# A two-layer hybrid decoder step: S5 gate projections placed between the last steps of the mLSTM head group

**Trace summary.** The page is one execution under the profiler, slowest core; times in us unless marked ns, Lnnn a source line. Parts: engine busy times, 40 slices in busy tenths (PEclk is TensorE's granted clock), DMA queues, the critical chain, the costliest instruction groups (busy, mean ns, idle before and its releaser), DMA issues.

```text
span 1166.1 us, 19435 instructions; the slowest of 8 cores (1157.4 to 1166.1 us)
## 1 busy us (share of the span) xinstructions
PE 897.6 (77%) x6964; PEld 442.5 (38%) x6964; DVE 659.6 (57%) x1329; ACT 475.0 (41%) x718; POOL 117.0 (10%) x164
## 2 busy tenths in 40 slices
PE   0266886777886789968999796788887879968992
PEld 0023442444443454323444353344443444423440
DVE  0255477866797731533573556976797732533564
ACT  0352133452544645654134124344543655554131
POOL 2000000006230001101000000005330001100000
PEclk9988896997999959989999998798998859989996
DMA  9943253300001245936967434320001245933264
GB/s 180 244 121 87 74 88 98 51 4 8 1 2 19 40 125 53 217 115 159 241 220 160 139 68 118 37 39 8 1 1 19 37 127 52 206 128 124 73 217 146
DMA packets 85693, 112.19 MB, mean 96 GB/s; under 512 B 10016, under 2 KB 55264, under 8 KB 84576
## 3 DMA queue, kind: packets, MB, share of 16 engines
q1 hardware_dynamic: 55344, 72.71, 20.9%
q0 software_dynamic: 30256, 38.24, 20.0%
HBM read 105.49 MB, written 26.91 MB: 114 GB/s over the span
## 4 chain that ended last, share of the span: by engine, by line
PE 57%; DVE 18%; issue 10%; ACT 9%; DMA 3%; SPq 2%; DVEq 1%; ACTq 0%
PE ps L685 23%; PE ps L1053 8%; PE ps L691 3%; DVE s_wch L1548 3%; PE ps L1029 3%; DVE s_F L1548 3%; PE ps L1009 3%; PE ps L710 2%; PE ps L900 2%; DMA s_bifs<-bifs 2%; SPq L2263 2%; PE ps L703 2%; ACT L1219 1%; DVE s_Cml L1556 1%; PE ps L987 1%
## 5 line engine op out<-in xcount | busy, mean ns | idle before, releaser
L685 PE MATMUL ps<-s_hnT,s_wch 128*128 128x512 bf16 x1536 | 393.9, 413 | 30.0 <-ACT s_qb L1224 14.3
L685 PEld LDWEIGHTS ps<-s_hnT,s_wch 128*128 128x128 bf16 x1536 | 153.1, 104 | 236.1 <-issue 98.6
L1219 ACT ACT_TABLE_LOAD x85 | 109.1, 1283 | 2.5 <-PEq L337 1.1
L1548 DVE TENSOR_TENSOR s_F<-ps,s_F 128x512 f32<-128x512 f32 x80 | 51.3, 686 | 103.2 <-ACT s_F L1449 63.1
L1053 PE MATMUL ps<-s_mix,s_wch 128*128 128x512 bf16 x384 | 94.9, 379 | 0.0
L691 PE MATMUL ps<-s_wch,s_hnT 128*128 128x260 bf16 (+1 forms) x512 | 65.9, 281 | 21.0 <-DVE s_F L1548 7.6
L691 PEld LDWEIGHTS ps<-s_wch,s_hnT 128*128 128x128 bf16 x512 | 49.0, 100 | 31.9 <-issue 22.5
L1224 ACT ACTIVATE s_F<-ps 128x512 f32<-128x512 f32 (+1 forms) x80 | 43.8, 603 | 30.7 <-PE ps L990 25.2
L1053 PEld LDWEIGHTS ps<-s_mix,s_wch 128*128 128x128 bf16 x384 | 37.4, 98 | 45.0 <-issue 1.1
L1548 DVE TENSOR_TENSOR s_ET<-ps,s_kf 128x512 bf16<-128x512 f32 x64 | 41.1, 684 | 21.9 <-PE ps L806 20.3
L2171 POOL DMA_DIRECT2D s_wch<-w_in x14 | 12.6, 901 | 387.0 <-PE ps L806 225.0
(11 more groups left out here) (310 smaller groups left out, 1442.7 us busy)
## 6 DMA issues: line engine op xcount, KB each, us to landing
s_wch<-w_in POOLq DMA_DIRECT2D x12, 1024.0 KB, 11.2
s_F<-c_rope SPq DMA_DIRECT2D x8, 1024.0 KB, 7.5
s_hnT<-xT SPq DMA_DIRECT2D x2, 2048.0 KB, 12.2
s_xb<-xT SPq DMA_DIRECT2D x2, 2048.0 KB, 20.4
s_F<-xT SPq DMA_DIRECT2D x2, 2048.0 KB, 25.9
s_mix<-xT SPq DMA_DIRECT2D x2, 2048.0 KB, 24.4
s_mix<-ck POOLq DMA_DIRECT2D x8, 512.0 KB, 7.0
s_F<-ck POOLq DMA_DIRECT2D x8, 512.0 KB, 9.0
```

The costliest lines, as they stand in the source:

```text
L685: ins = e.matmul(ps[:, :], lhsT=wb[:, kt, c0:c0 + 128], rhs=hnT[:, kt, ts(b)], start=(kt == 0), stop=(kt == 7))
L1219: e.preload_act_table_set(home)
L1548: return e.tensor_tensor(out=out, in0=a, in1=b, op=op)
```

**Old kernel.**

- median of 3 runs: 1163.69 us
- profiled execution, its own time: 1167.59 us
- its span (slowest core): 1166.1 us
- TensorE busy: 897.6 us (77%)
- VectorE busy: 659.6 us (57%)
- ScalarE busy: 475.0 us (41%), of it 109.1 in 85 table loads of 1283 ns
- mean granted TensorE clock, cores 0 to 7: 0.888 to 0.906
- chain that ended last: PE 57%, DVE 18%, issue 10%, ACT 9%, DMA 3%

**Computes.**

```python
(r_q, r_k, r_v, r_g, m_q, m_k, m_v, m_o, m_g, m_i, m_f,
 s_u, s_g, a_q, a_g) = jnp.split(jnp.einsum('btd,de->bte', hn, w_in), SPLIT_IDX, axis=-1)
...
mh, c_new, n_new, m_new = _mlstm(...)          # chunks of 128 tokens, one after another
mh = mh * jax.nn.sigmoid(heads(m_o, ML_HEADS))
ml_out = _head_norm(mh, ml_gn) * jax.nn.silu(m_g)
...
sy = jax.nn.gelu(sy)
sy = sy * jax.nn.sigmoid(jnp.einsum('btc,ce->bte', sy, s5_w_glu))
s5_out = sy * jax.nn.silu(s_g)                 # silu(s_g): the S5 gate
...
mix = jnp.concatenate([ret_out, ml_out, s5_out, xa_out], axis=-1)
y = x + jnp.einsum('bte,ed->btd', mix, w_out)
```

**Patch.** The four s5_gate steps move from behind x_fin of the last mLSTM block to between its last steps. Their output tiles are given out anew: block 0 to the gt tile, blocks 1 and 2 to kbuf, block 3 to the sq tiles; ScalarE waits for mLSTM's block 2 result before gate 0 and for block 3's before gate 3. The samples' sigmoid is computed as 0.5 * (1 + tanh(x / 2)), with the 0.5 in an existing VectorE multiplication and the 1 + in another.

```diff
-        yield from units[-1][0]
+        (xo, mean), (var, fin) = units[-1]
+        yield xo
+        yield "s5_gate", l, 0
+        yield mean
         yield "ms", l, 1
-        yield from units[-1][1]
-        for b in range(NBLK):
-            yield "s5_gate", l, b
+        yield "s5_gate", l, 1
+        yield var
+        yield "s5_gate", l, 2
+        yield fin
+        yield "s5_gate", l, 3
...
     def sgp(ft, b):
-        ix = ft * 4 + b
-        if ix < 4:
-            return kbuf2[:].rearrange("p a b c -> p (a b c)")[:, ts(ix)]
-        if ix < 6:
-            return P2[:, ix - 4, :]
-        return sq2[ix - 6][:, :]
+        if b == 0:
+            return P2[:, ft, :]
+        if b == NBLK - 1:
+            return sq2[ft][:, :]
+        return kbuf2[:, 2 - b, ft, :]
...
-                table(AF.Sigmoid)
-                e.activation(out=qk4[0:64, 3, 0:64], in_=bk(key)[0:64, 162:226], func=AF.Sigmoid).then_inc(*R.emptied(key))
+                e.activation(out=qk4[0:64, 3, 0:64], in_=bk(key)[0:64, 162:226], func=AF.Tanh, scale=0.5).then_inc(*R.emptied(key))
...
         def s5_gate(l, b):
             table(AF.Silu)
             if b == 0:
+                e.wait_ge(*mixed(l, 1, 2))
+            elif b == NBLK - 1:
                 e.wait_ge(*mixed(l, 1))
...
-                    ts1(osn[rr, 0, 32 * eh:32 * eh + 32], cq[rr], rc[rr], ALU.mult).then_inc(*(V.up() if eh == 0 else S.opart.up(l, 1)))
+                    ts1(osn[rr, 0, 32 * eh:32 * eh + 32], cq[rr], rc[rr], ALU.mult, 0.5, ALU.mult).then_inc(*(V.up() if eh == 0 else S.opart.up(l, 1)))
...
-                tt(osn[0:64, 0, :], bk(key)[0:64, 0:64], qk4[0:64, 3, 0:64], ALU.mult).then_inc(*R.emptied(key))
+                stt(osn[0:64, 0, :], qk4[0:64, 3, 0:64], 1.0, bk(key)[0:64, 0:64], ALU.add, ALU.mult).then_inc(*R.emptied(key))
```

**Effect.** Run time stayed within half a per cent, down by 0.47%.

The changed kernel took 1162.68 us (median of 20 runs) against 1168.34 us for the kernel before (median of 20 runs), a ratio of 0.9953 with a 95% interval of 0.9933 to 0.9972: 0.5% faster, about 5.5 us. In some executions the cores of one die run at a lower clock and the time is longer; the medians here are over all executions, the ratios and intervals over the undisturbed ones alone. In the profiled execution the slowest core, core 0, spans 1162.8 us; the median of the cores' spans is 1156.5 us on one die and 1150.3 on the other, where it was 1160.1 and 1158.8. The cores of one execution lie up to 9 us apart before and 16 us after, more than the effect, so the cause is read from one stretch, on all eight cores.

What follows compares the result with a forecast made beforehand. The prediction took TensorE to set the pace where the change acts; about 2.3 us of removed waits plus the clock gave 3.2 us for each of two layers, 6.4 together, hence 1157.3 us, range 1149 to 1165.

**What to carry to other kernels.**

Before a step is moved to an earlier place, follow which PSUM bank it will take there and who still holds it, in every layer or iteration: a ring that goes on turning gives each a different answer. A dense group of matmuls put into a wait ahead of a long run of small matmuls can be worth more than the wait, if it lifts the clock before they start: here 5.7 us hung on it, with a wait of 1.77. Where the cores of one execution differ by more than the effect, compare one stretch with fixed ends on all cores, and compare the layers with each other.

**What the runs showed of the hardware.**

TensorE's clock fell while the engine was busy without a gap. In the second layer of the changed kernel on core 0 the small fp32 products (16 rows deep, 2 to 128 columns) run back to back from 945.36. An early group of eight with 32 columns took 0.60 us, and the later group of the same shape 1.00:

```profile
946.29 0.60 PE L904 MATMUL ps<-s_kbuf,s_kf 16*64 16x32 f32 x8
...
947.93 1.00 PE L904 MATMUL ps<-s_kbuf,s_kf 16*64 16x32 f32 x8
```

Between 944.90 and 951.14 the engine is busy for 6.24 of 6.24 us, and the granted clock is 0.73 on average and 0.50 right behind. On the other seven cores the products stayed at the high level throughout (4.3 us), and the clock fell behind them: gate 1, whose sixteen matmuls take about 3.5 us at the high level (48 took 10.36), took 4.8 to 6.4 us on the cores with complete records. A busy TensorE is thus no sign that the clock will hold.

Two more numbers. The clock costs these small fp32 products nearly as much as wide ones (0.60 to 1.00 us for eight of 32 columns, 1.08 to 1.96 for eight of 128), though they have few columns. And a table load took 1.28 us each time, which agrees with the 1283 ns in the Trainium skill's "ScalarE: Activation LUTs", section "What ACT_TABLE_LOAD costs". The same section adds a drain of about 1380 ns to each switch of tables, about 2.66 us in all. In this place the trace shows less, and the measurement decides: in the kernel before on core 5 one activation ended at 428.92, the load began at 428.93 and the next activation at 430.23, 1.31 us for the switch.

```profile
428.70 0.22 ACT L1403 ACTIVATE s_osn<-ps 64x64 f32<-64x64 f32 x1
428.93 1.28 ACT L1219 ACT_TABLE_LOAD   x1
430.23 0.22 ACT L1405 ACTIVATE s_qk<-ps 64x64 f32<-64x64 f32 x1
```
